# Four late weight chunks loaded as halves, and fewer filler matmuls after tiles 27 and 29, in a decoder layer on eight cores

## The chip, the cores and the metric

One Trainium2 chip, eight cores, one program on all of them, float32 throughout. The metric is the device time of one execution in microseconds, that of the slowest core. Each core computes 32 of the 256 positions of the sequence and needs all the weights for it, so every core streams the whole set of weights from HBM. The cores exchange nothing.

## The reference

One post-norm decoder layer. In short:

```
proj = x @ w_in;  q, k, v, xr, gr = split(proj)
attn = softmax(q k^T * scale - slope * distance, causal) @ v          (8 heads of 64)
lru  = rg_lru(conv4(xr)) * gelu(gr)
x1   = layer_norm(ALPHA * x + concat(attn, lru) @ w_out)
h    = square(relu(x1 @ w_up + b_up))                                 (1024 -> 4096)
y    = layer_norm(ALPHA * x1 + h @ w_down + b_down)                   (4096 -> 1024)
```

The width is 1024. The weights are w_in (1024 x 2560), w_out (1024 x 1024), w_up (1024 x 4096) and w_down (4096 x 1024), some 48 MB together.

## The kernel before

**The stream of weights.** The weights lie in HBM as 46 chunks of 1 MB, each 128 rows (partitions) of 2048 float32, that is 8 KB a row. SyncE (SP) issues them in order into a ring of 17 slots (`slot(n)` is `ring[:, n % RING, :]`): chunks 0 to 9 are w_in, 10 to 13 w_out, 14 to 29 w_up, 30 to 45 w_down. From chunk 17 on SP waits until the chunk that used the slot before has been used up (L194). Slots of chunks 29 to 45 are not filled again. Each slot has a semaphore of its own, `slot_in`, and `arrived(n)` gives the value to wait for.

**The last chunk.** Chunk 45 comes in four transfers with a semaphore each (`last_in`, L197 and L198): its first half, and its second half in pieces of 512, 256 and 256 columns, laid out so that each piece serves all four column groups.

**The down projection.** `down(f)` (L404) handles tile f of the 32 tiles of 128 rows of w_down; chunk 30 + f // 2 holds tiles f and f + 1 for an even f, 1024 columns each. A tile is four matmuls of 128 x 32 by 128 x 256, one for each group of 32 partitions of `bank[1]` (the trace records eight for them, as each float32 matmul stands twice). Tile f of an even number waits for the whole chunk (L409, L410); the odd one follows with no wait. Chunk 45's tiles 30 and 31 are chunk 45's first half and its three pieces. All are in L417.

**The fillers.** `keep_busy(times)` (L434) transposes the identity into `bank[7]`, whose content is not used any more, `times` times after tile f according to the table `WARM` (L44). They have no part in the result. They are L437 in the profile.

**The end.** When tile 31 is done, VectorE takes the statistics of its quarter of each row (L680 to L684), TensorE combines them over the groups (L458), VectorE and ScalarE normalise (L687 to L697), and SP stores y.

The order on TensorE is written out by hand: up(0, k) for all k, up(1, k) for all k, the residual, then down(0) to down(31).

Of the kernel before, what the change touches and what calls it, by code (L numbers as in the profile page):

```python
# [25 lines left out]
D = 1024  # L26
# [14 lines left out]
CHUNK = 2048  # L41
RING = 17
BLK = 64
WARM = {23: 3, 24: 3, 25: 3, 26: 3, 27: 6, 29: 3}  # L44
ALPHA = 2.0 ** 0.25
SCALE = DH ** -0.5
LN_EPS = 1e-5
# [15 lines left out]
def hybrid_layer(nc, xt_d, w_in_d, w_out_d, w_up_d, w_dn_d, gate_d, par_d, rows_d, out_d):  # L63
    with ExitStack() as ctx:
# [3 lines left out]
        def sem(name):  # L68
            return ctx.enter_context(nc.semaphore(name))
# [48 lines left out]


        slot_in = [sem(f"slot_in{n}") for n in range(RING)]  # L120
        last_in = [sem(f"last_in{n}") for n in range(1 + len(LAST))]
        xt_in = sem("xt_in")
        par_in, rows_in, gate_in, out_done = sem("par_in"), sem("rows_in"), sem("gate_in"), sem("out_done")
# [29 lines left out]
        def slot(n):  # L153
            return ring[:, n % RING, :]

        def arrived(n):

            return slot_in[n % RING], 16 * (n // RING + 1)

        def used(n):  # L160

            if n < K0:
                return xr_ok, 2 * (n - XR0 + 1)
            if n < Q0:
                return k_ok, 2 * (n - K0 + 1)
            if n < V0:
                return q_ok, 1
            if n < GR0:
                return v_ok, 2
            if n < OUT0:  # L170
                return gr_ok, 1
            if n < UP0:
                return mix_used, n - OUT0 + 1
            if n < DN0:
                return up_used, n - UP0 + 1
            return down_used, n - DN0 + 1
# [4 lines left out]
        @block.sync  # L181
        def _(sy):

            sy.dma_start(slot(0), w_in_d[0]).then_inc(slot_in[0], 16)
            sy.dma_start(xt[:, :, :], xt_d).then_inc(xt_in, 16)
            sy.dma_start(rows, rows_d).then_inc(rows_in, 16)
            sy.dma_start(par[:, :], par_d).then_inc(par_in, 16)
            for n in range(1, N_CHUNKS):
                src = (w_in_d[n] if n < OUT0 else w_out_d[n - OUT0] if n < UP0 else w_up_d[n - UP0] if n < DN0
                       else w_dn_d[n - DN0])  # L190
                if n == RING - 2:
                    sy.wait_ge(spread_ok, N_ROWS // 512)
                if n >= RING:
                    sy.wait_ge(*used(n - RING))  # L194
                if n == N_CHUNKS - 1:

                    for h, c in enumerate([slice(0, D)] + [slice(D + G * a, D + G * b) for a, b in LAST]):  # L197
                        sy.dma_start(slot(n)[:, c], src[:, c]).then_inc(last_in[h], 16)  # L198
                else:
                    sy.dma_start(slot(n), src).then_inc(slot_in[n % RING], 16)  # L200
                if n == 1:
                    sy.dma_start(gate_c, gate_d).then_inc(gate_in, 16)
            sy.wait_ge(y_ok, 1)
            sy.dma_start(out_d, y[:, :]).then_inc(out_done, 16)
            sy.wait_ge(out_done, 16)
# [43 lines left out]
        def _(pe):  # L249
# [86 lines left out]
            for n in range(2):  # L336
                for g in range(G):
                    h = G * n + g
# [15 lines left out]
            for h in range(HEADS):  # L354
                if h % G == 0:
                    pe.wait_ge(pt_out, h // G + 1)
                r, c = (h % 2) * DH, (h // 2) * OWN
# [46 lines left out]
            def down(f):  # L404

                n, last = DN0 + f // 2, f == FF // P - 1
                if n == N_CHUNKS - 1:
                    pe.wait_ge(last_in[f % 2], 16)
                elif f % 2 == 0:  # L409
                    pe.wait_ge(*arrived(n))  # L410
                w = slot(n)[:, (f % 2) * D:(f % 2 + 1) * D]
                u, g0, b = f // 16, f // 4 % 4, f % 4
                for m, (a, c) in enumerate(LAST if last else [(0, QW)]):
                    if m > 0:
                        pe.wait_ge(last_in[1 + m], 16)
                    for g in range(G):
                        i = pe.matmul(bank[1][g * OWN:(g + 1) * OWN, a:c], h_t[:, u, b, g0 * OWN:(g0 + 1) * OWN],  # L417
                                      w[:, G * a + g * (c - a):G * a + (g + 1) * (c - a)], start=False,
                                      stop=last and c == QW)
                if last:  # L420
                    i.then_inc(down_ok, 1)
                elif f % 2 == 1:
                    i.then_inc(down_used, 1)
# [10 lines left out]
            def keep_busy(times):  # L434

                for n in range(times):
                    pe.transpose(bank[7][:, 0:P], ident[:, :], ident[:, :])  # L437
# [11 lines left out]
            for f in range(FF // P):  # L449
                if f == 4:  # L450
                    turn_h(1)
                if f == 16:
                    pe.wait_ge(ht_out, 2)
                down(f)
                keep_busy(WARM.get(f, 0))

# [310 lines left out]
```

## Time and profile before

| what | value |
|---|---|
| median of 2 runs | 161.39 us (161.07 to 161.71) |
| the profiled execution | 160.54 us |
| span of its slowest core, core 2 | 158.8 us |
| spans of its cores | 157.7 to 158.8 us |
| moved by DMA on core 2 | 49.87 MB, mean 314 GB/s |
| PE busy | 120.0 us, 76% |
| PEld, DVE, ACT, POOL busy | 63.6, 32.2, 29.7, 6.1 us |

A span runs from a core's first to its last instruction. The whole execution takes longer by what lies around the program.

### The profile page before, as it was taken

How to read it: one execution, taken by the hardware profiler on the slowest of the kernel's cores; microseconds unless marked ns; L12 is line 12 of the kernel's file. 1: busy time of each engine (PE TensorE's matmuls, PEld its weight loads, DVE VectorE, ACT ScalarE, POOL GpSimd, SP SyncE). 2: the span in 40 equal slices, each digit the busy share in tenths (PEclk: the TensorE clock that was granted, in tenths of full speed). 3: DMA queues.
4: the chain of work that ended last, by engine and by line, in shares of the span. 5: the costliest groups of instructions: out<-in, count | busy, mean ns of one | idle time of the engine just before them, and what ended most of it. 6: DMA issues, size and time to landing. Idle time of an engine off the chain costs nothing.

```text
span 158.8 us, 2081 instructions; the slowest of 8 cores (157.7 to 158.8 us)
## 1 busy us (share of the span) xinstructions
PE 120.0 (76%) x897; PEld 63.6 (40%) x897; DVE 32.2 (20%) x89; ACT 29.7 (19%) x56; POOL 6.1 (4%) x22
## 2 busy tenths in 40 slices
PE   0019999999999899999579994667946656577770
PEld 0018868378888643466322220013312112113320
DVE  0007049910030486203320120012000000000023
ACT  3000020510699715153200010000100000000000
POOL 7000610000000000000000000000000000000000
PEclk9999999959999999999956988555775555558998
DMA  4999999999999999999999999999999999999920
GB/s 122 248 294 308 341 353 326 355 349 338 342 359 326 330 345 332 357 363 326 345 328 347 268 322 328 336 359 343 328 357 345 322 367 340 326 349 349 271 84 33
DMA packets 7649, 49.87 MB, mean 314 GB/s; under 512 B 980, under 2 KB 1364, under 8 KB 1748
## 3 DMA queue, kind: packets, MB, share of 16 engines
q1 hardware_dynamic: 7640, 49.74, 94.0%
q8 instruction: 7, 0.11, 0.3%
q14 instruction: 2, 0.02, 0.0%
HBM read 49.60 MB, written 0.13 MB: 313 GB/s over the span
## 4 chain that ended last, share of the span: by engine, by line
DMA 45%; PE 42%; SPq 8%; DVE 2%; issue 1%; ACT 0%
DMA ring<-w_dn_dram 20%; PE bank L259 20%; DMA ring<-w_up_dram 18%; PE bank L325 9%; SPq L200 8%; DMA xt<-xt_dram 6%; PE bank L252 3%; PE bank L305 2%; PE bank L292 2%; PE bank L372 2%; PE bank L394 1%; PE bank L417 1%; PE bank L359 1%; PE bank L339 1%; PE bank L315 0%
## 5 line engine op out<-in xcount | busy, mean ns | idle before, releaser
L259 PE MATMUL bank<-xt,ring 128*128 128x256 f32 x128 | 31.5, 408 | 11.5 <-DMA xt<-xt_dram 11.5
L417 PE MATMUL bank<-ring,decay 128*32 128x256 f32 (+2 forms) x272 | 27.3, 533 | 13.0 <-DMA ring<-w_dn_dram 12.9
L259 PEld LDWEIGHTS bank<-xt,ring 128*128 128x128 f32 x128 | 26.2, 207 | 17.1 <-DMA xt<-xt_dram 11.4
L394 PE MATMUL bank<-ring,root 128*32 128x512 f32 x128 | 19.9, 769 | 5.1 <-DMA ring<-w_up_dram 4.6
L417 PEld LDWEIGHTS bank<-ring,decay 128*32 128x32 f32 x272 | 9.1, 142 | 29.1 <-DMA ring<-w_dn_dram 20.4
L325 PE MATMUL bank<-ring,xt 128*128 128x512 f32 x32 | 14.2, 595 | 0.0
L394 PEld LDWEIGHTS bank<-ring,root 128*32 128x32 f32 x128 | 4.0, 128 | 18.8 <-DMA ring<-w_up_dram 9.2
L680 DVE BATCH_NORM_STATS2 part_stats<-bank 128x6 f32<-128x256 f32 x1 | 0.4, 432 | 45.5 <-PE bank L417 45.5
L325 PEld LDWEIGHTS bank<-ring,xt 128*128 128x128 f32 x32 | 5.9, 191 | 7.1 <-issue 7.1
L534 ACT ACTIVATE dev<-neg_var,eps 128x1 f32<-128x1 f32 x1 | 0.3, 295 | 41.3 <-DVE neg_var L689 41.3
L532 ACT COPY decay<-bank 128x512 f32<-128x512 f32 x2 | 1.2, 586 | 32.1 <-PE bank L401 32.1
L668 DVE TENSOR_TENSOR gate_r<-bank,spread 128x512 f32<-128x512 f32 x2 | 1.4, 692 | 24.6 <-PE bank L394 24.6
L581 DVE SCALAR_TENSOR_TENSOR xc<-xrp,par,xc 128x256 f32<-128x256 f32 x12 | 5.8, 485 | 0.4
L252 PE MATMUL bank<-ring,spread_w 4*128 4x512 f32 x10 | 5.0, 629 | 0.0
L437 PE MATMUL bank<-ident 128*128 128x128 f32 x21 | 4.0, 309 | 0.0
L475 ACT COPY xrp<-bank 128x256 f32<-128x256 f32 x4 | 1.5, 373 | 13.2 <-PE bank L259 13.2
L597 DVE TENSOR_TENSOR gate_i<-gate_i,xc 128x1024 f32<-128x1024 f32 x1 | 1.2, 1226 | 13.4 <-ACT gate_i L490 13.4
L305 PE MATMUL bank<-ring,xt 128*32 128x128 f32 x128 | 3.9, 274 | 0.0
L305 PEld LDWEIGHTS bank<-ring,xt 128*32 128x32 f32 x128 | 3.4, 110 | 1.1 <-issue 1.1
L372 PE MATMUL bank<-ring,cat 128*32 128x256 f32 x64 | 3.7, 380 | 0.0
L292 PE MATMUL bank<-xc,gate_w 128*128 128x256 f32 x16 | 3.6, 379 | 0.0
L437 PEld LDWEIGHTS bank<-ident 128*128 128x128 f32 x21 | 2.4, 151 | 3.0 <-issue 3.0
(129 smaller groups left out, 81.6 us busy)
## 6 DMA issues: line engine op xcount, KB each, us to landing
ring<-w_up_dram SPq DMA_DIRECT2D x16, 1024.0 KB, 26.7
ring<-w_dn_dram SPq DMA_DIRECT2D x15, 1024.0 KB, 32.8
ring<-w_in_dram SPq DMA_DIRECT2D x10, 1024.0 KB, 21.3
ring<-w_out_dram SPq DMA_DIRECT2D x4, 1024.0 KB, 33.2
xt<-xt_dram SPq DMA_DIRECT2D x1, 1024.0 KB, 10.2
ring<-w_dn_dram SPq DMA_DIRECT2D x1, 512.0 KB, 32.4
prob<-gates_dram SPq DMA_DIRECT2D x1, 256.0 KB, 13.1
ring<-w_dn_dram SPq DMA_DIRECT2D x1, 256.0 KB, 30.4
```

Of the source, the lines that this page charges most:

```text
L200: sy.dma_start(slot(n), src).then_inc(slot_in[n % RING], 16)
L252: pe.matmul(bank[2 + n][:, :], spread_w[:, :], rows[:, 512 * n:512 * (n + 1)], start=True, stop=True).then_inc(spread_ok, 1)
L259: i = pe.matmul(dst, w[:, j % 2, k, :], xt[:, k, :], start=k == 0, stop=k == KT - 1)
L292: i = pe.matmul(bank[(0, 1, 6, 7)[j]][:, n * SEQ:(n + 1) * SEQ], gate_w[:, n, j, :], xc[:, j * SEQ:(j + 1) * SEQ], start=True, stop=True)
L305: i = pe.matmul(dst[g * OWN:(g + 1) * OWN, 0:P], xt[:, k, FIRST_OWN:], w[:, k % 4, g * P:(g + 1) * P], start=k == 0, stop=k == KT - 1)
L325: i = pe.matmul(bank[4 + s][:, :], xt[:, k, s * P:(s + 1) * P], w[:, k % 4, :], start=k == 0, stop=k == KT - 1)
L339: i = pe.matmul(bank[2 + n][g * OWN:(g + 1) * OWN, 0:SEQ], qt[:, h, :], kt[:, h // 2, :], start=True, stop=True)
L372: i = pe.matmul(bank[3][g * OWN:(g + 1) * OWN, 0:QW], cat[:, k, :], w[:, n % 2, g * QW:(g + 1) * QW], start=n == 0, stop=n == KT - 1)
L394: i = pe.matmul(bank[4 + u][g * OWN:(g + 1) * OWN, :], x1_t[:, k % 2, (k // 2) * OWN:(k // 2 + 1) * OWN], w[:, g, :], start=k == 0, stop=k ...
L417: i = pe.matmul(bank[1][g * OWN:(g + 1) * OWN, a:c], h_t[:, u, b, g0 * OWN:(g0 + 1) * OWN], w[:, G * a + g * (c - a):G * a + (g + 1) * (c ...
L437: pe.transpose(bank[7][:, 0:P], ident[:, :], ident[:, :])
L581: V.scalar_tensor_tensor(dst, xrp[:, j, t:t + SEQ], par[:, c:c + 1], bias_t[:, j, :] if t == 0 else dst, ALU.mult, ALU.add).then_inc(conv_ ...
```

## The change

Chunks 41, 42, 43 and 44 (tiles 22 to 29) are each loaded by two transfers of 1024 columns, 512 KB, with a semaphore for each half. `down(f)` waits for its own half. The table of fillers has three at tile 27 in place of six, and none at tile 29.

```
-WARM = {23: 3, 24: 3, 25: 3, 26: 3, 27: 6, 29: 3}
+WARM = {23: 3, 24: 3, 25: 3, 26: 3, 27: 3}
+HALVED = range(41, 45)
...
+        half_in = {n: [sem(f"half_in{n}_{h}") for h in range(2)] for n in HALVED}
...
+                elif n in HALVED:
+
+                    for h in range(2):
+                        c = slice(h * D, (h + 1) * D)
+                        sy.dma_start(slot(n)[:, c], src[:, c]).then_inc(half_in[n][h], 16)
                 else:
                     sy.dma_start(slot(n), src).then_inc(slot_in[n % RING], 16)
...
                 if n == N_CHUNKS - 1:
                     pe.wait_ge(last_in[f % 2], 16)
+                elif n in HALVED:
+                    pe.wait_ge(half_in[n][f % 2], 16)
                 elif f % 2 == 0:
                     pe.wait_ge(*arrived(n))
```

## Rows read from the trace of the kernel before

**Rows 1.** The page, parts 2 and 3: 40 slices of the span, DMA queue.

```profile
DMA  4999999999999999999999999999999999999920
GB/s 122 248 294 308 341 353 326 355 349 338 342 359 326 330 345 332 357 363 326 345 328 347 268 322 328 336 359 343 328 357 345 322 367 340 326 349 349 271 84 33
...
q1 hardware_dynamic: 7640, 49.74, 94.0%
```

**Rows 2.** Spans and mean granted clock of cores.

```profile
core 0: 157.9 us, clock 0.843
...
core 2: 158.8 us, clock 0.826
core 3: 158.2 us, clock 0.820
...
core 7: 158.5 us, clock 0.840
```

**Rows 3.** The chain of waits of core 2, its end: start us, us, what.

```profile
119.63 32.44 DMA ring<-w_dn_dram
...
152.12 1.34 PE bank L417 x24
...
153.47 0.36 PE bank L417 x8
...
154.82 0.40 PE bank L458 x2
```

**Rows 4.** Timeline of TensorE on core 2: start us, us, engine, line, operation.

```profile
141.04 1.93 PE L417 MATMUL bank<-ring,decay 128*32 128x256 f32 x16 [1.07 <-DMA ring<-w_dn_dram]
...
147.03 0.64 PE L417 MATMUL bank<-ring,decay 128*32 128x256 f32 x8 [0.87 <-DMA ring<-w_dn_dram]
147.60 0.55 PE L437 MATMUL bank<-ident 128*128 128x128 f32 x3
...
148.65 0.87 PE L437 MATMUL bank<-ident 128*128 128x128 f32 x6
150.50 1.07 PE L417 MATMUL bank<-ring,decay 128*32 128x256 f32 x16 [0.98 <-DMA ring<-w_dn_dram]
151.50 0.55 PE L437 MATMUL bank<-ident 128*128 128x128 f32 x3
152.12 1.67 PE L417 MATMUL bank<-ring,decay 128*32 128x256 f32 x32
```

**Rows 5.** Timeline of TensorE on core 3.

```profile
147.33 1.08 PE L417 MATMUL bank<-ring,decay 128*32 128x256 f32 x8
...
149.18 0.64 PE L417 MATMUL bank<-ring,decay 128*32 128x256 f32 x8
149.75 0.87 PE L437 MATMUL bank<-ident 128*128 128x128 f32 x6
150.55 1.07 PE L417 MATMUL bank<-ring,decay 128*32 128x256 f32 x16
...
152.03 1.08 PE L417 MATMUL bank<-ring,decay 128*32 128x256 f32 x32
```

**Rows 6.** The issues of chunk 45 on core 3 (L198), duration in ns.

```profile
L198 SPq DMA_DIRECT2D ring<-w_dn_dram x4: 2611/2812/4077, 119.4 to 129.1; - x4
...
DMA to landing us min/median/max: 22.8/27.3/31.1
```

**Rows 7.** Stretches of core 2: busy time by engine, granted clock, DMA share, GB/s.

```profile
113.50:116.90 3.40, 1.55 (x26) 0.64 (x29) 0.00 (x0) 0.59 (x1) 0.00 (x0) 1.00 1.05 342
116.90:120.30 3.40, 2.33 (x28) 0.77 (x24) 0.00 (x0) 0.00 (x0) 0.00 (x0) 0.50 1.02 366
...
147.60:151.00 3.40, 2.42 (x33) 1.43 (x33) 0.00 (x0) 0.00 (x0) 0.00 (x0) 1.00 0.94 269
```

**Rows 8.** The stretch from 147 to 150, core 2 and then core 0.

```profile
147.00:150.00 3.00, 2.49 (x25) 1.26 (x25) 0.00 (x0) 0.00 (x0) 0.00 (x0) 1.00 0.91 228
...
147.00:150.00 3.00, 3.00 (x24) 1.27 (x17) 0.00 (x0) 0.00 (x0) 0.00 (x0) 0.60 0.97 254
```

## The prediction

> **What bounds the kernel now.** I read the page first. In the forty slices the DMA engines are full from the second slice to the 37th, at about 345 GB/s, and the one queue that loads weights takes 94.0% of sixteen engines' span [rows 1]. The work is a stream of 46 chunks of 1 MB, and compute hides under it or waits for it. So the first question about any edit near the end is whether it makes the last bytes land sooner. The second is how much work stands behind the last landing.
>
> Then the cores. The slowest of eight counts; it is core 2 with 158.8 us, and the fastest shown has 157.9 [rows 2]. The profiled execution took 160.54 us as a whole, 1.7 us around the span of core 2.
>
> Then core 2's chain of waits. It runs through a DMA issued at 119.63 that lands 32.44 us later, at 152.07: the first half of chunk 45. Behind it come 1.34 us of L417, a last piece of 0.36 us, and a fixed tail through L458 to y [rows 3]. In the timeline of TensorE the same core shows an idle stretch before nearly every chunk that ends with a DMA: chunk 43 starts at 147.03 after 0.87 idle, chunk 44 at 150.50 after 0.98, chunk 45 at 152.12 [rows 4]. TensorE is not late on this core, fillers included.
>
> It is late on others. Core 3 has no idle time before 152.03; its last block of 32 matmuls takes 1.08 us and ends at 153.1 [rows 5]. Its last piece of chunk 45 was issued at 129.1 and landed 22.8 us later, at 151.9 (the shortest of the four landings belongs to the last issue) [rows 6]. So on core 3 TensorE ends 1.2 us after the data, on core 2 only 0.4 us after it (153.47 + 0.36). Core 3 still has the shorter span, 158.2 against 158.8 [rows 2]. The end is set by a core that follows its data.
>
> **The change part by part.** The bytes and their order stay. Nothing waits for a slot of chunks 41 to 45, so earlier use of a half frees no transfer.
>
> Fillers. Six at tile 27 take 0.87 us, three at tile 29 take 0.55 us, and three cost 0.55 where six cost 0.87, all at full clock [rows 4]. Removed: 0.32 us at tile 27 and at most 0.55 us at tile 29. On core 2 both stand in idle time, since 0.98 us of idle follow the first and the last filler ends at 152.05, just before the landing at 152.07: worth 0. On core 3 both are on the path, with the earlier halves on top. Its last matmul can't come before 151.9 + 0.4, so it gains at most 153.1 - 152.3 = 0.8 us. That core is 0.6 us faster than core 2 already, so for the slowest core this is 0.
>
> Halves. Tiles 22, 24, 26 and 28 start when 512 KB have landed, about 1.5 us (half of some 3.1 us between chunks) sooner. Tile 28 leaves its place between 150.50 and 151.0 for one near 148.9. Only the placement of matmuls changes on core 2: chunk 44's second half still lands at 150.46 or so, tile 29 takes 0.5 us at full and 1.0 us at half clock [rows 5], and is over by 151.5, before chunk 45. So 0. Tensor waits become eight instead of four; nothing else is queued behind them than the next tile.
>
> Clock. The fillers and bunched matmuls keep TensorE busy at the end. Between 147.6 and 151.0 core 2 was busy 2.42 us and the clock stayed at 1.00 (2.4 GHz). Between 113.5 and 116.9 it was busy 1.55 us, and in the next stretch it had 0.50 (1.2 GHz) [rows 7]. With the change I place on core 2, from 147.6 to 151.0, three fillers (0.46), tile 28 (0.57) and the start of tile 29 (0.52): 1.55 us, like the stretch before the fall. So I expect the clock at 0.50 for chunk 45 on most cores. The price: eight matmuls of 256 columns take 1.08 us at half clock and 0.64 at full, start to end [rows 5]; the last block of tiles 30 and 31 takes 1.08 at full when all data is there, so about 2.1 at half. Core 2 would start at 152.12 and end at 154.2 in place of 153.83: +0.37. L458 (0.40 us of the chain) gets at most some 0.1 more. Ends of this term: 0 if the clock holds or falls after 154, +0.5 if it falls before 152. I take +0.4, as the count of 1.55 us is that of the row that fell.
>
> SP's queue. Four more transfers are issued, 17 instead of 13 from chunk 41 on counting chunk 45's four. Each issue is held back by the queue (the four of L198 start 119.4 to 129.1 on core 3) and lands more than 22 us later [rows 6]. If the queue holds as many transfers as now, about eleven, chunk 45's last piece is issued some ten chunk-halves later, near 140, and still has over 10 us. Hidden: 0.
>
> The transfers themselves. Eight transfers read 4 KB out of every 8 KB row; before, only chunk 45's first half did that. Lower end: 0, because on core 2 chunk 45's first half is there 1.62 us after chunk 44 was, the rest 1.35 us after that (the starts at 150.50, 152.12 and the last piece at 153.47), together 2.97 us, no more than whole chunks take (147.03 to 150.50) [rows 3, 4]. Upper end: from 147 to 150, when chunk 45's half rows were read, core 2 moved 228 GB/s at a DMA share of 0.91 and core 0 254 at 0.97 [rows 8], against 346 as the mean of the five slices before [rows 1]. Full engines with fewer bytes are slower packets, not less work. If all 4.19 MB went at the mean of the two, 241, they would take 17.4 us instead of 12.1: +5.3. Below zero I see nothing, since smaller packets save no bytes. What speaks for a value near the lower end: engines that run ahead read first halves while others read second halves, in chunk 45 all of them meet at first halves alone; and the 23rd slice drops to 268 with whole rows too [rows 1]. I take +0.4, near the arrivals.
>
> A sentence on a page: the Trainium skill, "DMA: Bandwidth & Descriptors", section "Latency and other measured facts", tells that row pitches at large powers of two slow HBM copies, which it puts down, as an inference, to channels hit in step. By it reading one half of each row could be slower than whole rows; the dip in [rows 8] would agree, the arrivals in [rows 4] would not, and the sum would be the first rival's.
>
> Sum: 160.54 + 0 (fillers) + 0 (halves) + 0.4 (clock) + 0.4 (transfers) = 161.3 against the profiled execution. The median of the two runs shown is 0.85 higher, 161.39; so the forecast is 162.2 us.
>
> **The rivals.**
> A. Half rows are slow wherever they are read. Place: the stream from chunk 41 to 44. Price +5.3, with the clock's +0.4: 167.1 us. For it is the rate in [rows 8] at a nearly full share. Against it: chunk 45 arrives in 2.97 us. It decides beyond 2% from about half of that price, when the eight transfers lose 2.8 us together.
> B. The clock holds (TensorE's activity suffices, or the fall comes after 154) and transfers cost nothing. Then core 2 stays and the cores with a late TensorE gain up to 0.8 us. In executions where such a core is the slowest this shows: 161.39 less 0 to 0.6, about 161.1. For it: on core 3 eight matmuls still took 1.08 us at 147.33 and 0.64 at 149.18 [rows 5], so its clock rose late, and tiles that start sooner can raise it sooner. Against: my 1.55 us.
> C. The split does not do what it says: sixteen engines run up to some us apart, so that a first half is complete hardly before the second. Then only the fillers go. The clock falls more rarely as tiles 28 and 29 stay together: 161.6 us. Against it: chunk 45's first half is there 0.6 us and more before its quarters [rows 4] and 1.3 us before the end.
>
> **How the numbers follow.** Forecast (a small loss, clock and transfers): 0.58. A, at least in half: 0.10. B: 0.24. C: 0.06. A gain over 2% would need the last bytes 3.2 us sooner, which no part does; I leave 0.02 for it. Two per cent, 3.2 us, is about what a measurement of this kernel tells from no change. Faster 0.02, same 0.88, slower 0.10. The range: low 160.6 takes in B with its full 0.6 and some spread of the runs (161.07 to 161.71); high 164.5 takes in the clock's 0.5 and transfers up to +2.6, half of their upper end. Left out is most of A.
>
> **What would show it.** Right: in the after profile chunk 45's first half lands on the slowest core at the same time within 0.5 us; tiles 22 to 29 show as groups of eight matmuls, each with its own wait; the granted clock between 152 and 154 is 0.50 on the slowest core and its last block takes about 2 us. Wrong on transfers: GB/s under 300 between 135 and 147 with the share near 1.0, all landings later. Wrong on the clock: 1.00 to the end (B). Wrong on the path: a span of the slowest core that is below 158, which would mean that TensorE's lateness, not the data, set the measured times.

## The result, and the profile after

The changed kernel takes 163.55 us (median of 11, 162.79 to 164.7); the kernel before, on the same chip, 161.12 us (median of 10, 160.35 to 161.85). The ratio is 1.0151, with a 95% interval of 1.0116 to 1.0186: slower by 2.4 us, where the forecast had +0.8. In some executions of either kernel the cores of one die show a lower clock and take longer; all ratios, and the mean spans further down, leave these out. The profiled execution's spans are 160.1 to 161.8 us, against 157.7 to 158.8 before.

The page after, parts 2 and 3, answers to [rows 1]:

```profile
DMA  4999999999999999999999999999999999999810
GB/s 134 237 288 325 346 310 344 328 365 332 330 344 336 354 350 340 346 346 334 352 330 330 361 308 310 308 342 350 336 348 371 324 340 339 272 321 215 291 57 32
DMA packets 8225, 49.87 MB, mean 308 GB/s; under 512 B 1044, under 2 KB 1428, under 8 KB 2836
...
q1 hardware_dynamic: 8216, 49.74, 93.2%
```

The bytes are the same, 49.87 MB. The engines are as full as before up to the 37th slice. But slices 35 to 38 (138 to 154 us) moved 272, 321, 215 and 291 GB/s where the kernel before had 326, 349, 349 and 271. So the stream runs slower in the time in which the half rows are read; whether it is their reading that slows it is what the experiments ask.

Cores after, to [rows 2]:

```profile
core 0: 160.4 us, clock 0.826
...
core 2: 160.1 us, clock 0.814
core 3: 161.8 us, clock 0.846
...
core 7: 160.9 us, clock 0.824
```

The end of the chain of waits on core 3, now the slowest, to [rows 3], and the issues of chunk 45 on it (L200 now), to [rows 6]:

```profile
132.21 22.54 DMA ring<-w_dn_dram
...
154.79 1.97 PE bank L426 x32
...
157.75 0.40 PE bank L467 x2
```

```profile
L200 SPq DMA_DIRECT2D ring<-w_dn_dram x4: 1227/1719/3061, 132.2 to 138.8; - x4
...
DMA to landing us min/median/max: 17.2/19.5/22.5
```

The chain has the same form as before. Only the landing of chunk 45's first half has moved: 132.21 + 22.54 = 154.75 us here, 152.07 on the slowest core before. The first issue of L200 and its longest time to landing give this number for every core; the mean of the eight is 154.0 after, and from L198 in the same way 151.3 before, 2.8 us later. The mean span grew by 2.6 us (158.25 to 160.86). The block of 32 matmuls behind the landing took 1.97 us, against 1.34 + 0.36 with a gap of 0.02 before.

The timeline of TensorE on core 3 after, to [rows 4] and [rows 5]; a group x8 is one tile:

```profile
145.54 0.64 PE L426 MATMUL bank<-ring,decay 128*32 128x256 f32 x8
...
146.79 0.64 PE L426 MATMUL bank<-ring,decay 128*32 128x256 f32 x8
147.36 0.55 PE L446 MATMUL bank<-ident 128*128 128x128 f32 x3
150.28 1.08 PE L426 MATMUL bank<-ring,decay 128*32 128x256 f32 x8 [2.38 <-DMA ring<-w_dn_dram]
151.30 0.90 PE L446 MATMUL bank<-ident 128*128 128x128 f32 x3
152.33 2.29 PE L426 MATMUL bank<-ring,decay 128*32 128x256 f32 x16
154.79 1.92 PE L426 MATMUL bank<-ring,decay 128*32 128x256 f32 x32 [0.17 <-DMA ring<-w_dn_dram]
```

Tiles wait for their own halves, as written: tile 27 waits by itself behind tile 26 of the same chunk. Tiles 28 and 29 stand together (x16), as TensorE reached them late. But tile 27 (150.28) comes 3.5 us after tile 26 (146.79), where a whole chunk took some 3.1. In that gap the same core shows, to [rows 7] and [rows 8]:

```profile
146.30:149.70 3.40, 1.47 (x14) 0.58 (x13) 0.00 (x0) 0.00 (x0) 0.00 (x0) 1.00 0.93 202
149.70:153.10 3.40, 2.68 (x19) 0.90 (x19) 0.00 (x0) 0.00 (x0) 0.00 (x0) 0.51 0.86 295
153.10:156.50 3.40, 3.10 (x44) 1.35 (x40) 0.00 (x0) 0.00 (x0) 0.00 (x0) 0.50 0.31 114
...
148.00:150.00 2.00, 0.00 (x0) 0.00 (x0) 0.00 (x0) 0.00 (x0) 0.00 (x0) 0.93 0.98 199
150.00:152.00 2.00, 1.72 (x11) 0.70 (x11) 0.00 (x0) 0.00 (x0) 0.00 (x0) 0.50 0.88 307
```

Two things are to be seen. The DMA engines are busy 0.93 of the time and move 202 GB/s. And after a stretch with 1.47 us of matmuls the granted clock went from 1.00 to 0.50 and stayed there until chunk 45 was done. By the last two lines it fell just before 150 us (0.93, then 0.50), while TensorE waited 2.38 us for the half of tile 27. The first filler that the change takes out stands behind tile 27, so on this core its absence can't have brought the fall.

### The profile page after: what moved, and what is told of

Read it like the earlier page. It is cut to its first block, busy times and chain, and to the rows that moved or that the text cites. A ratio compares the mean times of both kernels' runs of the same rounds, so it can differ in the third digit from the quotient of the medians.

```text
span 161.8 us, 2073 instructions; the slowest of 8 cores (160.1 to 161.8 us)
## 1 busy us (share of the span) xinstructions
PE 117.4 (73%) x891; PEld 63.2 (39%) x891; DVE 32.2 (20%) x89; ACT 29.6 (18%) x56; POOL 6.1 (4%) x22
## 2 busy tenths in 40 slices
DMA packets 8225, 49.87 MB, mean 308 GB/s; under 512 B 1044, under 2 KB 1428, under 8 KB 2836
## 4 chain that ended last, share of the span: by engine, by line
PE 42%; DMA 37%; SPq 16%; DVE 2%; issue 1%; ACT 0%
PE bank L266 20%; DMA ring<-w_up_dram 16%; SPq L205 15%; DMA ring<-w_dn_dram 14%; PE bank L332 9%; DMA xt<-xt_dram 7%; PE bank L259 3%; PE bank L312 2%; PE bank L299 2%; PE bank L379 2%; PE bank L401 1%; PE bank L426 1%; SPq L207 1%; PE bank L366 1%; PE bank L346 1%
## 5 line engine op out<-in xcount | busy, mean ns | idle before, releaser
L266 PE MATMUL bank<-xt,ring 128*128 128x256 f32 x128 | 32.5, 418 | 12.1 <-DMA xt<-xt_dram 12.1
L266 PEld LDWEIGHTS bank<-xt,ring 128*128 128x128 f32 x128 | 26.8, 212 | 17.9 <-DMA xt<-xt_dram 12.1
L401 PE MATMUL bank<-ring,root 128*32 128x512 f32 x128 | 17.7, 694 | 5.1 <-DMA ring<-w_up_dram 4.6
L476 ACT COPY spread<-bank 128x512 f32<-128x512 f32 x5 | 2.9, 585 | 2.2 <-PE bank L259 2.2
L299 PEld LDWEIGHTS bank<-xc,gate_w 128*128 128x128 f32 x16 | 3.0, 190 | 0.4
```

The lines of the kernel that those rows point to most:

```text
L266: i = pe.matmul(dst, w[:, j % 2, k, :], xt[:, k, :], start=k == 0, stop=k == KT - 1)
L299: i = pe.matmul(bank[(0, 1, 6, 7)[j]][:, n * SEQ:(n + 1) * SEQ], gate_w[:, n, j, :], xc[:, j * SEQ:(j + 1) * SEQ], start=True, stop=True)
L401: i = pe.matmul(bank[4 + u][g * OWN:(g + 1) * OWN, :], x1_t[:, k % 2, (k // 2) * OWN:(k // 2 + 1) * OWN], w[:, g, :], start=k == 0, stop=k ...
L476: nc.scalar.copy(spread[:, 512 * b:512 * (b + 1)], bank[2 + b][:, :]).then_inc(spread_out, 1)
```

## The experiments

Ratios are to the kernel before, run beside each on the same chip, with 95% intervals. Three questions: is it the halves or the fillers; if the halves, is it their number and size or their place in HBM; and what does this say of chunk 45 in the kernel before.

| run | ratio | interval |
|---|---|---|
| changed kernel | 1.0151 | 1.0116 to 1.0186 |
| changed kernel, second time | 1.0143 | 1.0105 to 1.0181 |
| halves only | 1.0183 | 1.0124 to 1.0242 |
| fillers only | 1.0017 | 0.9990 to 1.0043 |
| halves in blocks of their own | 1.0027 | 0.9998 to 1.0056 |
| rows 12 KB apart | 1.0060 | 1.0020 to 1.0100 |
| rows 16 KB apart | 1.0115 | 1.0080 to 1.0151 |
| fifteen chunks, half rows | 1.0378 | 1.0329 to 1.0426 |
| fifteen chunks, blocks | 1.0072 | 1.0042 to 1.0101 |
| chunk 45 in blocks | 0.9994 | 0.9966 to 1.0022 |
| chunks 41 to 45 in blocks | 1.0004 | 0.9970 to 1.0038 |
| split by partitions, neighbours | 1.0561 | 1.0485 to 1.0638 |
| split by partitions, alternating | 0.9978 | 0.9923 to 1.0032 |

**Halves alone, fillers alone.**

```
-WARM = {23: 3, 24: 3, 25: 3, 26: 3, 27: 3}
+WARM = {23: 3, 24: 3, 25: 3, 26: 3, 27: 6, 29: 3}     # halves only: the changed kernel with this
```

> The halved chunks 41 to 44 alone, with the fillers of the kernel before (six at tile 27, three at tile 29). Theory T (the transfers of half rows are slower and bring all of the loss): 1.015 of the time before, chunk 45's first half some 2.7 us later. Theory C (the lost fillers let the clock fall, and that is the loss): near 1.00, as the fillers are back.

> The shorter table of fillers alone, whole chunks as before. T: 1.00 within 0.003; with no halves the last landing stays. C: 1.003 to 1.015, as the clock has fallen when chunk 45 is worked on. My prediction's clock term says +0.4 us at most (1.0025).

Measured 1.0183 and 1.0017. The halves carry the loss; giving the fillers back to them doesn't help. The shorter table of fillers alone costs 0.3 us at its central value, and zero lies in its interval. The first half of chunk 45 lands at 156.5 us in the mean of the eight cores with the halves, and at 154.0 with the fillers alone. The granted clock of the slowest core of each while chunk 45 is worked on, first halves only (core 4), then fillers only (core 3):

```profile
156.00:158.00 2.00, 2.00 (x17) 0.71 (x13) 0.00 (x0) 0.00 (x0) 0.00 (x0) 0.50 0.23 85
```

```profile
154.00:156.00 2.00, 1.32 (x22) 0.57 (x24) 0.00 (x0) 0.00 (x0) 0.00 (x0) 1.00 0.31 111
156.00:158.00 2.00, 1.32 (x32) 0.47 (x24) 0.56 (x2) 0.00 (x0) 0.00 (x0) 1.00 0.02 8
```

On the first the clock is low with all fillers in place; on the second it is full with the shorter table. The lost fillers alone are neither needed for the fall nor enough for it on these cores.

**The place of a half in HBM.** The next kernel keeps every packet, transfer, semaphore, wait and filler of the changed kernel and moves only the bytes in HBM: each half is 512 KB in a row. The one after it leaves a gap of 4 KB behind each row, a later one a gap of 8 KB; in these two, chunks 41 to 44 are read from a tensor of their own in HBM.

```
+    block_h = src.rearrange("(b q) (t c) -> b (q t) c", b=2, t=2)[h]       # own blocks
-    sy.dma_start(slot(n)[:, c], src[:, c]).then_inc(half_in[n][h], 16)
+    sy.dma_start(slot(n)[:, c], block_h).then_inc(half_in[n][h], 16)
...
+    sy.dma_start(slot(n)[:, c], w_pad_d[n - HALVED[0]][:, c]).then_inc(half_in[n][h], 16)     # padded rows
...
+    shared["w_pad"] = np.concatenate([shared["w_dn"][HALVED[0] - DN0:HALVED[-1] + 1 - DN0],
+                                      np.zeros((len(HALVED), P, D), np.float32)], axis=2)     # later 2 * D
```

> The changed kernel, but each half of chunks 41 to 44 lies in HBM as one block of 512 KB, so a transfer reads 128 rows of 4 KB that follow each other; packets, transfers, semaphores and fillers are those of the changed kernel. T in the form 'every other 4 KB of HBM' says the loss goes: 1.00 to 1.004. T in the form 'packets of 4 KB or more transfers cost time wherever they read' says 1.012 to 1.018, as in the changed kernel.

> The changed kernel, but the rows of chunks 41 to 44 lie 12 KB apart in HBM (1024 unused columns behind each row), so a half still reads 4 KB pieces with gaps between them, and these start now at odd and even multiples of 4 KB in turn. If what costs is that all reads of a transfer have the same place within 8 KB: 1.00 to 1.005. If what costs is a gap between pieces as such, or their size: 1.012 to 1.018.

> As the kernel with rows 12 KB apart, but 16 KB apart (2048 unused columns behind each row), so all 4 KB pieces of a transfer start again at one and the same place within 8 KB. If the common place is what costs: at least the changed kernel's loss, 1.015 to 1.04. If a gap between rows helps by itself: near the 1.006 of the 12 KB rows.

Measured 1.0027, 1.0060 and 1.0115. With own blocks the loss falls to 1.0027, from 1.0143 (the changed kernel's second time, on another chip) or 1.0183 (halves only, measured beside it), though the same number of packets of the same size is moved. This run's page:

```profile
GB/s 131 237 298 304 354 318 352 336 316 318 342 354 334 328 306 360 336 332 328 344 328 324 350 342 318 350 338 342 326 332 354 334 338 331 329 323 286 224 18 32
DMA packets 8225, 49.87 MB, mean 306 GB/s; under 512 B 1044, under 2 KB 1428, under 8 KB 2836
```

The count of packets is that of the changed kernel, and slices 34 to 36 hold 331, 329 and 323. The padded rows: 8 KB apart 1.0143, 16 KB apart (again all pieces at one place within 8 KB) 1.0115, 12 KB apart (two places in turn) 1.0060. Of the three, these intervals tell only 12 KB from 8 KB, and only just. The slowest of eight cores is a noisy measure; the mean span of all eight tells more. Against the kernel before beside each it grew as follows (plus or minus two standard errors, rough where only four executions stand behind it, which is so for the last three lines; the second and third of those were not on one chip):

| run | mean span, us |
|---|---|
| fillers only | +0.06 (0.25) |
| halves in blocks of their own | +0.39 (0.20) |
| rows 12 KB apart | +0.53 (0.18) |
| rows 16 KB apart | +1.67 (0.39) |
| changed kernel, second time (8 KB) | +2.58 (0.33) |
| halves only (8 KB) | +2.73 (0.27) |

So 12 KB is nearly as good as own blocks and clearly better than 16 KB. A gap between the pieces isn't what costs, nor is the other tensor, as the rows 16 KB apart lie in one too. The common place within 8 KB fits these two. It isn't the whole account: it called for at least the changed kernel's loss at 16 KB, and 16 KB costs less than 8 KB. Why is open.

**More of it.** With `HALVED = range(30, 45)` fifteen chunks are loaded in halves, once as half rows and once as blocks.

> The changed kernel with all of chunks 30 to 44 loaded as half rows, fifteen in place of four. H with a loss per chunk as in the four (0.6 us each): +9 us, 1.055. If engines run apart enough to even out first and second halves after a while, the loss saturates: 1.02 to 1.03.

> The same fifteen chunks in halves that are blocks of their own in HBM: as many packets, transfers, semaphores and waits as in the run of fifteen half rows. H: 1.000 to 1.008. P: as slow as that run.

Measured 1.0378 (+6.1 us) and 1.0072 (+1.2 us). Packets and transfers cost at most 0.08 us a chunk (1.2 / 15), as the 1.2 us hold whatever the shorter table of fillers costs. The half rows cost 0.33 us a chunk more, (6.1 - 1.2) / 15, against (1.0143 - 1.0027) x 163.9 / 4 = 0.48 with four chunks. Neither forecast of the expectation was met: the loss per chunk falls somewhat with their number, and does not end. Why it falls was not tested. Stretches of 3 us, first of the half rows (core 5), then of the blocks (core 0):

```profile
114.00:117.00 3.00, 2.63 (x24) 0.40 (x16) 0.00 (x0) 0.00 (x0) 0.00 (x0) 0.50 1.09 249
117.00:120.00 3.00, 0.34 (x8) 0.04 (x6) 0.00 (x0) 0.00 (x0) 0.00 (x0) 0.50 0.91 232
120.00:123.00 3.00, 2.12 (x16) 0.36 (x16) 0.00 (x0) 0.00 (x0) 0.00 (x0) 0.50 1.00 370
123.00:126.00 3.00, 2.17 (x16) 0.41 (x16) 0.00 (x0) 0.00 (x0) 0.00 (x0) 0.50 1.02 255
126.00:129.00 3.00, 1.08 (x8) 0.20 (x8) 0.00 (x0) 0.00 (x0) 0.00 (x0) 0.50 0.94 289
129.00:132.00 3.00, 2.05 (x16) 0.41 (x16) 0.00 (x0) 0.00 (x0) 0.00 (x0) 0.50 1.03 380
```

```profile
117.00:120.00 3.00, 1.45 (x16) 0.40 (x16) 0.00 (x0) 0.00 (x0) 0.00 (x0) 0.61 1.04 352
120.00:123.00 3.00, 2.05 (x20) 0.34 (x16) 0.00 (x0) 0.00 (x0) 0.00 (x0) 0.50 0.95 339
123.00:126.00 3.00, 2.40 (x20) 0.46 (x21) 0.00 (x0) 0.00 (x0) 0.00 (x0) 0.50 1.00 339
126.00:129.00 3.00, 1.88 (x20) 0.29 (x16) 0.00 (x0) 0.00 (x0) 0.00 (x0) 0.50 1.03 347
```

In these stretches the rate swings between 232 and 380 GB/s with half rows, at a share near 1.0; with blocks it holds at 339 to 352. The good stretches don't make up for the bad ones.

**Chunk 45.** It is read as half rows in the kernel before. The next kernel is that one with each of the four pieces of chunk 45 in its own block; the one after it has chunks 41 to 44 in halves as blocks as well, and all fillers.

```
+    piece = src.rearrange("p c -> (p c)")[P * c.start:P * c.stop].rearrange("(p c) -> p c", p=P)
-    sy.dma_start(slot(n)[:, c], src[:, c]).then_inc(last_in[h], 16)
+    sy.dma_start(slot(n)[:, c], piece).then_inc(last_in[h], 16)
```

> The kernel before with only chunk 45 laid out anew in HBM, so that each of its four pieces (1024, 512, 256, 256 columns) is one block. Theory H (reads of one half of each 8 KB row are what is slow): the dip of the rate while chunk 45 is read goes, and the last landing comes up to 0.9 us sooner, 0.994 to 1.000. Rival P (the dip is that of small packets at the end of the stream): the dip stays, 1.000.

> Halved chunks 41 to 44 and the four pieces of chunk 45 all in blocks of their own, with the fillers of the kernel before. H: no half-row read is left; the time is that of the kernel before or a little less, 0.994 to 1.002. P: 1.003 and more, as small packets cost by themselves. If starting tiles half a chunk sooner is worth anything, it shows here against the run with only chunk 45 in blocks.

Measured 0.9994 and 1.0004. The stretch from 147 to 150 of the first, core 2 and then core 0, to [rows 8]:

```profile
147.00:150.00 3.00, 2.53 (x30) 0.97 (x27) 0.00 (x0) 0.00 (x0) 0.00 (x0) 1.00 0.94 312
...
147.00:150.00 3.00, 2.54 (x25) 1.41 (x25) 0.00 (x0) 0.00 (x0) 0.00 (x0) 0.81 0.89 313
```

The dip to 228 and 254 is gone, so it did come from half rows. Yet nothing is won: at the very end of the stream the dip costs no time that can be measured. The last piece of chunk 45 lands at 152.6 us in the mean of the eight cores with the dip and without it. What changes is the work ahead of it: from 147 to 150 the cores move 295 GB/s in the mean in place of 246, and from 150 to 153 their DMA engines are busy 0.19 of the time in place of 0.41. So the engines are done sooner on the whole and the last landing doesn't move; what holds it is open, and no run was made for it. The second kernel does what the halves were to do, without their cost, and equals the kernel before: a start half a chunk sooner is worth nothing here. No version beat the kernel before beyond its interval.

**Two transfers by partitions.** As many transfers as in the changed kernel, but of whole 8 KB rows, with both waits ahead of the even tile.

```
+    r = slice(h * P // 2, (h + 1) * P // 2)            # neighbours; alternating: slice(h, P, 2)
+    sy.dma_start(slot(n)[r, :], src[r, :]).then_inc(half_in[n][h], 16)
```

> Chunks 41 to 44 in two transfers each by partitions (rows 0 to 63, rows 64 to 127), 8 KB whole rows; tiles wait for both; fillers of the changed kernel. As many transfers and semaphores as the changed kernel, packets of 8 KB. Theory H (half-row reads): 1.000 to 1.004. If it is the number of transfers that costs: 1.010 and more.

> The split by partitions again, but rows 0, 2, 4, ... in one transfer and rows 1, 3, 5, ... in the other, so that each transfer writes to both halves of the partitions. If writing to only 64 neighbouring partitions at a time made the split by partitions slow (1.056): 1.000 to 1.008. If a transfer of 64 rows is slow by itself: 1.04 to 1.06. (Every transfer reads 8 KB pieces 16 KB apart.)

Measured 1.0561 and 0.9978. The alternating rows show that four more transfers and semaphores are free. They also read 8 KB pieces 16 KB apart at no cost, where 4 KB pieces 16 KB apart had one: a gap and a common start don't cost by themselves. The neighbouring ones brought a cost that I had not thought of. Stretches of 4 us of the slowest core of each, first neighbours, then alternating:

```profile
136.00:140.00 4.00, 1.93 (x16) 0.68 (x16) 0.00 (x0) 0.00 (x0) 0.00 (x0) 0.50 1.02 250
144.00:148.00 4.00, 1.94 (x16) 0.60 (x16) 0.00 (x0) 0.00 (x0) 0.00 (x0) 0.50 1.00 227
```

```profile
136.00:140.00 4.00, 2.69 (x24) 1.07 (x28) 0.00 (x0) 0.00 (x0) 0.00 (x0) 0.50 1.00 342
144.00:148.00 4.00, 2.52 (x22) 1.07 (x19) 0.00 (x0) 0.00 (x0) 0.00 (x0) 0.50 1.02 356
```

## Why the prediction was right in its range and short in its size

It said 162.2 us, 160.6 to 164.5, most likely within 2% and slower; 163.55 is inside, at 1.5%.

It had +0.8 us for the change, though, and the change brought +2.4. That the range held it is owed to its upper bound, which let transfers cost up to +2.6; the middle was missed by a factor of three. And two per cent is not the least that can be told from no change here: the interval is 1.0116 to 1.0186.

- **What bounds the kernel.** Right. The slowest core's chain still ends in a landing, and the landing of chunk 45's first half moved as the span did (2.8 and 2.6 us in the mean).
- **Fillers, halves, SP's queue at 0.** Borne out. Fillers alone 1.0017 with 1 in the interval, and +0.06 us in the mean span; halves without their cost 1.0004; the last piece was issued at 138.8 on core 3 and landed 17.2 us later, where I had said near 140 and over 10. (From chunk 41 on there are 12 transfers instead of 8, not 17 instead of 13; the four more are right.)
- **Clock at +0.4.** The clock was low for chunk 45 as forecast: in the stretch from 152 to 154 it was 0.50 to 0.57 on six cores and 1.00 on two. But it did not come by the way written. I had counted 1.55 us for three fillers, tile 28 near 148.9 and the start of tile 29. On the slowest core the stretch ahead of the fall had 1.47 us of other matmuls (up to tile 26 and its fillers) and a wait for a late half; on core 2 tile 28 started at 150.96, after 1.91 us of waiting. With fillers alone no core was below 0.81 from 152 to 154, and one (core 2, 0.54) from 154 to 156. So that 1.47 lies beside 1.55 is luck, and on the slowest core the fall came with the late half. Halves in blocks of their own, where half rows bring no loss, come nearer to what I wrote: there the last block took 1.98 us, against at most 1.7 in the kernel before, on three of eight cores, with +0.39 us in the mean span for everything together. The size was less than forecast: on the slowest core the last block took 1.97 us against some 1.72, +0.25, and L458's successor 0.40 as before.
- **Transfers at +0.4. This step failed in its size.** I had both bounds, 0 and +5.3, and chose the end given by the arrivals of chunk 45. The runs give (1.0143 - 1.0027) x 163.9 = 1.9 us for the half rows (give or take 0.8, by the two intervals; 2.2 by the mean spans) and, from fifteen chunks in blocks, at most 4 x 0.08 = 0.3 us for packets: about 2.2 us. Two reasons for my choice fell. One was that arrivals at the end of the stream can price a transfer within it: with chunk 45 in blocks its dip is gone and the time stays. The other was that engines which run apart even out first and second halves: with fifteen chunks the loss per chunk fell only from 0.48 to 0.33 us. That a slice of whole rows drops to 268 too was no evidence either way.
- **Rival A.** It had the right mechanism and a price of 5.3 us for four chunks, over twice what they cost; the mean of its bad stretch was taken for all of the stream, and the swings to 370 and above were not reckoned with. It also had the loss wherever half rows are read, and chunk 45 is an exception. B fell with the landings. C fell: tiles start on their halves where TensorE isn't late.
- **The signs.** That chunk 45's first half would land at the same time within 0.5 us was wrong: 154.75 against 152.07. That all landings come later, the sign against the transfers' price, came. The low rates came at a share near 1.0, but most of them behind the stretch named (135 to 147): 199 GB/s from 148 to 150. The sign for the clock, 0.50 between 152 and 154 and a last block of about 2 us, came, but not for the reason given.

On the rule of pitches, from the Trainium skill, "DMA: Bandwidth & Descriptors", section "Latency and other measured facts": it also says that 4 KiB more of pitch restored the rate. Its figures are for pitches from 512 KiB. Here pieces of 4 KB at 8 KB showed the loss and 4 KB more of pitch gave most of it back (1.0060), so the runs agree in that. That 16 KB, again a power of two, cost less than 8 KB (+1.67 against +2.58 us) doesn't follow from it. That channels of the memory are behind it stays an inference.

## What to carry to other kernels

To load a chunk in parts, lay each part out in HBM as a block of its own; half of each 8 KB row of a row-major chunk, in a stream that fills the DMA engines, cost 0.5 us per MB with four chunks and 0.3 with fifteen. Rows 4 KB longer did nearly as well as blocks; rows 8 KB longer did not. Other widths of row were not measured. Judge a transfer by GB/s beside the DMA share (full engines with fewer bytes), in the middle of the stream, and not by when the last one arrives. And ask first whether an earlier start is worth anything: where the last block waits for the last bytes, it is not.

## What the runs showed of the hardware that I had not expected

Loading 4 MB as whole rows to 64 neighbouring partitions at a time cost 9 us (172.84 against 163.91, 1.0561). The same rows in alternating order cost nothing (0.9978), with a rate of 342 to 356 GB/s in place of 227 to 250. The reading is not a likely cause: the neighbours' 512 KB lie in a row in HBM, as those of own blocks do. The Trainium skill, "DMA: Bandwidth & Descriptors", section "The descriptor swizzle", says that a port of SBUF serves either partitions below 64 or those from 64 on; sixteen engines that write to 64 neighbours would share half the ports. The trace's rates agree with it, but which port a packet took is not in it.
